# The rotary exchange of the attention projection, moved from TensorE to VectorE, with its cosines on GpSimd

**Trace summary.** How to read it: one execution, slowest core, us unless ns; L and a number is a source line. 1 busy time by engine, 2 the same in 40 slices (tenths; PEclk the granted TensorE clock), 3 DMA queues, 4 the chain that set the end, 5 groups by cost and what they waited for, 6 DMA issues and landing times.

```text
span 2225.5 us, 29914 instructions
## 1 busy us (share of the span) xinstructions
PE 2203.2 (99%) x12353; PEld 1920.6 (86%) x12353; DVE 1381.4 (62%) x1863; ACT 913.7 (41%) x1368; POOL 203.7 (9%) x313
## 2 busy tenths in 40 slices
PE   8999999999999999999999999999999999999999
PEld 7888888887888888888888898888889899999997
DVE  6988822667566564586762277655237867666754
ACT  4322212557654454342222153222126766555442
POOL 0000000000332340000000000000000034320000
PEclk9999999999999999999999999999999999999999
DMA  9776533221222222355543336565323233346864
GB/s 325 217 228 195 174 103 100 75 67 41 76 76 76 76 76 76 114 158 183 170 152 103 102 112 195 180 186 165 112 95 94 66 111 114 114 133 181 246 183 159
DMA packets 300385, 300.86 MB, mean 135 GB/s; under 512 B 9648, under 2 KB 267288, under 8 KB 300248
## 3 DMA queue, kind: packets, MB, share of 16 engines
q1 hardware_dynamic: 299648, 298.69, 43.2%
q10 hardware_dynamic: 600, 0.25, 0.0%
HBM read 297.86 MB, written 1.05 MB: 134 GB/s over the span
## 4 chain that ended last, share of the span: by engine, by line
PE 87%; DVE 5%; ACT 3%; DMA 2%; POOL 1%; SPq 1%; issue 1%; ACTq 0%; DVEq 0%
PE PS L1901 13%; PE PS L1907 13%; PE PS L1902 13%; PE PS L1887 6%; PE PS L1889 6%; PE PS L1888 6%; PE PS L1921 4%; PE PS L1926 4%; PE PS L1922 4%; DMA raw<-in_ffn_w 2%; PE PS L2451 2%; DVE WL L1184 1%; PE PS L2510 1%; PE PS L2462 1%; PE PS L2171 1%
## 5 line engine op out<-in xcount | busy, mean ns | idle before, releaser
L1184 DVE TENSOR_TENSOR WL<-raw,WH 128x1024 fp32r<-128x1024 f32 x412 | 499.6, 1249 | 347.7 <-ACT WH L718 347.0
L718 ACT CAST WH<-raw 128x1024 fp32r<-128x1024 f32 x412 | 412.3, 1047 | 383.2 <-PE PS L1889 259.6
L1901 PE MATMUL PS<-hH,WH 128*128 128x512 f32 (+1 forms) x1536 | 541.8, 363 | 0.5 <-DVE sg L1449 0.5
L1902 PE MATMUL PS<-hL,WH 128*128 128x512 f32 (+1 forms) x1536 | 538.3, 361 | 0.0
L1907 PE MATMUL PS<-hH,WL 128*128 128x512 f32 (+1 forms) x1536 | 335.4, 361 | 0.0
L1901 PEld LDWEIGHTS PS<-hH,WH 128*128 128x128 f32 x1536 | 290.0, 189 | 44.7 <-DVE sg L1449 0.9
L1902 PEld LDWEIGHTS PS<-hL,WH 128*128 128x128 f32 x1536 | 290.1, 189 | 43.9 <-issue 0.7
L1907 PEld LDWEIGHTS PS<-hH,WL 128*128 128x128 f32 x1536 | 263.9, 189 | 44.3
L1212 DVE SCALAR_TENSOR_TENSOR mraw<-mraw,cst 128x1024 f32<-128x1024 f32 x196 | 242.3, 1279 | 16.1 <-DMA mraw<-in_w_mod 15.1
L1887 PE MATMUL PS<-hidH,WH 128*128 128x512 f32 (+1 forms) x576 | 214.4, 372 | 0.0
L1888 PE MATMUL PS<-hidL,WH 128*128 128x512 f32 (+1 forms) x576 | 213.9, 371 | 0.0
(11 more groups left out here) (277 smaller groups left out, 3504.5 us busy)
## 6 DMA issues: line engine op xcount, KB each, us to landing
raw<-in_ffn_w SPq DMA_DIRECT2D x176, 512.0 KB, 5.3
mraw<-in_w_mod SPq DMA_DIRECT2D x132, 512.0 KB, 4.7
raw<-in_w_in SPq DMA_DIRECT2D x52, 1024.0 KB, 5.2
raw<-in_ffn_w SPq DMA_DIRECT2D x44, 1024.0 KB, 4.9
raw<-in_w_branch_attn SPq DMA_DIRECT2D x8, 1024.0 KB, 5.1
raw<-in_w_branch_gla SPq DMA_DIRECT2D x8, 1024.0 KB, 5.1
raw<-in_w_out SPq DMA_DIRECT2D x8, 1024.0 KB, 5.1
mfirst_b<-in_w_mod SPq DMA_DIRECT2D x8, 512.0 KB, 11.9
```

Of the source, the lines that this page charges most:

```text
L718: nc.scalar.copy(half(WH, n % 2, e, rows), half(raw, n % 2, e, rows)).then_inc(hi_ready, 1)
L1184: nc.vector.tensor_tensor(half(WL, n % 2, e, rows), half(raw, n % 2, e, rows), half(WH, n % 2, e, rows).bitcast(F32), ALU.subtract).then_i ...
L1901: mm(o, wh[:, kt, cols], rh[:, kt, 0:T], start=kt == 0, stop=False)
L1902: mm(o, wh[:, kt, cols], rl[:, kt, 0:T], start=False, stop=False)
```

**Timings so far.**

| quantity | before |
|---|---|
| median of 3 executions | 2226.77 us (2226.24 to 2226.85) |
| profiled execution, its own time | 2227.31 us |
| its span | 2225.5 us |
| TensorE matmuls busy (PE) | 2203.2 us, 99% |
| TensorE weight loads busy (PEld) | 1920.6 us, 86% |
| VectorE busy (DVE) | 1381.4 us, 62% |
| ScalarE busy (ACT) | 913.7 us, 41% |
| GpSimd busy (POOL) | 203.7 us, 9% |
| granted TensorE clock | 1.00 throughout |

**Computes.**

```python
def rotate_pairs(x, cos, sin):
    x1, x2 = jnp.split(x.astype(jnp.float32), 2, axis=-1)
    ...
    return jnp.concatenate([x1 * cos - x2 * sin, x1 * sin + x2 * cos], axis=-1)

def axial_rope(x, tabs):
    cos_r, sin_r, cos_c, sin_c = tabs
    x_row, x_col = jnp.split(x, 2, axis=-1)
    return jnp.concatenate([rotate_pairs(x_row, cos_r, sin_r), rotate_pairs(x_col, cos_c, sin_c)], axis=-1)
...
    q = axial_rope(rmsnorm(aq.reshape(B, S, ATTN_HEADS, ATTN_HEAD_DIM), q_norm_w), tabs)
    k = axial_rope(rmsnorm(ak.reshape(B, S, ATTN_KV_HEADS, ATTN_HEAD_DIM), k_norm_w), tabs)
    kc = rmsnorm(akc.reshape(B, L, ATTN_KV_HEADS, ATTN_HEAD_DIM), k_norm_w)
    y_attn = window_attention(q, k, v, kc, vc, sink)
```

**Change tried.** The columns of the query and key weights are written into WH and WL in another order, so that the two channels of a rotation pair lie on neighbouring partitions; norm weights and tables are reordered on the host to match. A VectorE shuffle within groups of 32 partitions exchanges the neighbours, in one instruction for a pair of heads, and the 20 exchange matmuls with their waits go. GpSimd multiplies by the cosines. A reordered unit is cast in halves of its rows, not of its columns, so TensorE waits for both halves before its first tile. In the attention, the casts of unit n+3 move from the end of set 0 into sets 1 and 2, the gate weights' casts move to sets 2 to 4 or behind them, and the small Exp of each pair of heads goes ahead of the second large one. The first scores now stand before the second sum of squares.

```diff
@@ -352,6 +352,16 @@
                 return t[:, par, e * UN // 2:(e + 1) * UN // 2]
             return t[:, par, :].rearrange("p (k e c) -> p e k c", k=KT, e=2)[:, e]
 
+        PAIRED_UNITS = {START[("attn_proj", l)] + j for l in range(DEPTH) for j in range(1, 6)}
+
+        def paired(t, par, kh):
+
+            return t[:, par, kh * UN // 2:(kh + 1) * UN // 2].rearrange("p (q b s) -> p q b s", b=P // 4, s=2)
+
+        def unpaired(par, kh):
+
+            return raw[:, par, kh * UN // 2:(kh + 1) * UN // 2].rearrange("p (q s b) -> p q b s", s=2, b=P // 4)
+
         def tokens(k):
 
             return T2 if k < 3 else S
...
@@ -665,6 +675,18 @@
                         pool.wait_ge(sq_add_c, adds_c(n) - ADDED + kt)
                     nc.gpsimd.tensor_tensor(sq[:, 0, S:T2], sq[:, 0, S:T2], sq[:, kt, S:T2], ALU.add).then_inc(sq_add_c, 1)
 
+            def cosines(l, j):
+
+                t = tile0 * l + 2 * (j - 1)
+                if j == 1:
+                    pool.wait_ge(qk_n, 2 * (l + 1))
+                else:
+                    pool.wait_ge(q_n, 8 * l + 2 * (j - 1))
+                if t:
+                    pool.wait_ge(qk_rot, t)
+                nc.gpsimd.tensor_tensor(qt[:, :, 0, :], rotated_buf(j)[:, :, 0:S], ropeC[:].unsqueeze(1).to_broadcast([P, 2, S]),
+                                        ALU.mult).then_inc(q_cos, 2)
+
             def sinks(l, i):
 
                 A0, kv = set0[l], SETS[l][i][0]
...
@@ -683,6 +705,8 @@
                 pool.wait_ge(hid_lo, GROUPS * (2 * l + 1))
                 nc.gpsimd.memset(gw_raw[:], 0.0).then_inc(gw_zero, 1)
                 add_squares(3 * l + 1)
+                for j in range(1, 6):
+                    cosines(l, j)
                 for i in range(len(SETS[l])):
                     sinks(l, i)
                 for h in range(GH):
...
@@ -712,6 +736,9 @@
                 if n >= 2:
                     act.wait_ge(half_done, 2 * n - 2)
                 for e in range(2) if only is None else (only,):
+                    if n in PAIRED_UNITS:
+                        nc.scalar.copy(paired(WH, n % 2, e), unpaired(n % 2, e)).then_inc(hi_ready, 1)
+                        continue
                     if e and n in PAIR_OF:
                         f, count = PAIR_OF[n]
                         act.wait_ge(gate_in[f], 16 * count)
...
@@ -923,10 +950,12 @@
                 for e in range(2):
                     act.wait_ge(at_negmax, 2 * (2 * (A0 + i) + e + 1))
                     for g in (2 * e, 2 * e + 1):
-                        nc.scalar.activation(prob[:, g, 0:nkb * P], PS[:, g, 0:nkb * P], ACT.Exp, bias=small[:, 8 + g:9 + g],
-                                             scale=head_scales(l)[:, GRP * kv + g, qb:qb + 1], accum_out=small[:, 16 + g:17 + g])
-                    act.wait_ge(at_nm, 2 * (A0 + i) + e + 1)
-                    nc.scalar.activation(small[:, 24 + 2 * e:26 + 2 * e], small[:, 12 + 2 * e:14 + 2 * e], ACT.Exp).then_inc(at_exp, 1)
+                        if g % 2:
+                            act.wait_ge(at_nm, 2 * (A0 + i) + e + 1)
+                            nc.scalar.activation(small[:, 24 + 2 * e:26 + 2 * e], small[:, 12 + 2 * e:14 + 2 * e], ACT.Exp)
+                        ins = nc.scalar.activation(prob[:, g, 0:nkb * P], PS[:, g, 0:nkb * P], ACT.Exp, bias=small[:, 8 + g:9 + g],
+                                                   scale=head_scales(l)[:, GRP * kv + g, qb:qb + 1], accum_out=small[:, 16 + g:17 + g])
+                    ins.then_inc(at_exp, 1)
                 for g in (1, 3):
                     act.wait_ge(at_rden, 2 * (A0 + i) + g // 2 + 1)
                     nc.scalar.activation(prob[:, g, 0:nkb * P], prob[:, g, 0:nkb * P], ACT.Copy,
...
@@ -952,7 +981,12 @@
                     ended = [t for t, _, end in GATE_STEPS[l][i] if end == KT]
                     if i:
                         result(i - 1)
-                    parts(i, range(nkb))
+                    parts(i, range(2))
+                    if i == 1:
+                        prep(n + 3, only=0)
+                    elif 2 <= i < 5:
+                        gate_weights(l, i - 2)
+                    parts(i, range(2, nkb))
                     if i == 0:
                         prep(n + 2, only=0)
                     for t in ended[:-1]:
...
@@ -961,16 +995,16 @@
                         exps(l, i + 1)
                     if i == 0:
                         prep(n + 2, only=1)
+                    elif i == 1:
+                        prep(n + 3, only=1)
                     for t in ended[-1:]:
                         gate_copy(l, t, 7)
-                    if i == 0:
-                        prep(n + 3)
-                    if i < 3:
-                        gate_weights(l, i)
                     if i == LR_SET[l]:
                         prep_rank(n + 4)
                 prep(n + 5)
                 result(len(sets) - 1)
+                for i in range(len(sets), 5):
+                    gate_weights(l, i - 2)
                 act.wait_ge(half_done, 2 * (n + 5))
                 nc.scalar.copy(lrT[0:2 * RANK, :], PS[0:2 * RANK, LR_BANK, :])
                 nc.scalar.copy(lrT[6 * RANK:8 * RANK, :], PS[0:2 * RANK, LR_BANK, :]).then_inc(lr_hi, 1)
...
@@ -1181,6 +1215,10 @@
                     return
                 for e in range(2) if only is None else (only,):
                     dve.wait_ge(hi_ready, 2 * n + e + 1)
+                    if n in PAIRED_UNITS:
+                        nc.vector.tensor_tensor(paired(WL, n % 2, e), unpaired(n % 2, e), paired(WH, n % 2, e).bitcast(F32),
+                                                ALU.subtract).then_inc(lo_ready, 1)
+                        continue
                     nc.vector.tensor_tensor(half(WL, n % 2, e, rows), half(raw, n % 2, e, rows),
                                             half(WH, n % 2, e, rows).bitcast(F32), ALU.subtract).then_inc(lo_ready, 1)
...
@@ -1488,31 +1526,30 @@
                         nc.vector.scalar_tensor_tensor(qn[:, e, :], PS[:, 2 + e, :], vecT[:, K_NORM + l:K_NORM + l + 1], qrs[:, e, :],
                                                        ALU.mult, ALU.mult).then_inc(qk_n, 1)
 
-                def cosines(j):
-                    for e, (t, T) in enumerate(qk_tiles(l, j)):
-                        if j == 1:
-                            dve.wait_ge(qk_n, 2 * l + e + 1)
-                        else:
-                            dve.wait_ge(q_n, 8 * l + 2 * (j - 2) + e + 1)
-                        if t >= 2:
-                            dve.wait_ge(qk_rot, t - 1)
-                        nc.vector.tensor_tensor(qt[:, e, 0, :], rotated_buf(j)[:, e, 0:S], ropeC[:], ALU.mult)
-
                 def square_sums(j):
                     dve.wait_ge(q_sq, 8 * l + 2 * (j - 1))
                     own = slice((j - 2) * qtokens(l) // 16, (j - 1) * qtokens(l) // 16)
                     nc.vector.tensor_reduce(qred[:, own], squares_buf(l, j).rearrange("p (b i) -> p b i", i=32), AX.X, ALU.add,
                                             apply_transpose=True).then_inc(q_red, 1)
 
-                def sines(j):
-                    for e, (t, T) in enumerate(qk_tiles(l, j)):
-                        dve.wait_ge(qk_swap, t + 1)
-                        nc.vector.tensor_tensor(qt[:, e, 1, :], PS[:, 2 * (j % 3) + e, 0:S], ropeS[:], ALU.mult).then_inc(qk_parts, 1)
+                def shuffled(j):
+                    t = tile0 * l + 2 * (j - 1)
+                    if j == 1:
+                        dve.wait_ge(qk_n, 2 * (l + 1))
+                    else:
+                        dve.wait_ge(q_n, 8 * l + 2 * (j - 1))
+                    if t:
+                        dve.wait_ge(qk_rot, t)
+                    nc.vector.stream_shuffle(qt[:, :, 1, :], rotated_buf(j)[:, :, 0:S], PARTNER).then_inc(qk_shuffled, 2)
+                    dve.wait_ge(qk_shuffled, t + 2)
+                    nc.vector.tensor_tensor(qt[:, :, 1, :], qt[:, :, 1, :], ropeS[:].unsqueeze(1).to_broadcast([P, 2, S]),
+                                            ALU.mult).then_inc(qk_parts, 2)
 
                 def rotated(j):
-                    for e, (t, T) in enumerate(qk_tiles(l, j)):
-                        dve.wait_ge(qk_parts, t + 1)
-                        nc.vector.tensor_tensor(rotated_buf(j)[:, e, 0:S], qt[:, e, 0, :], qt[:, e, 1, :], ALU.add).then_inc(qk_rot, 1)
+                    t = tile0 * l + 2 * (j - 1)
+                    dve.wait_ge(qk_parts, t + 2)
+                    dve.wait_ge(q_cos, t + 2)
+                    nc.vector.tensor_tensor(rotated_buf(j)[:, :, 0:S], qt[:, :, 0, :], qt[:, :, 1, :], ALU.add).then_inc(qk_rot, 2)
 
                 def low(j):
                     for e, (t, T) in enumerate(qk_tiles(l, j)):
...
@@ -1524,24 +1561,21 @@
                 prep(n + 2)
                 prep(n + 3)
                 k_normed()
-                cosines(1)
+                shuffled(1)
                 square_sums(2)
-                sines(1)
```

(83 more changed lines are left out.)

**Predicted.** TensorE was taken to bound the kernel where the change acts. Exchange 8.8, less 1.5 for layer 1's waits, plus 2.5 in attention gave 9.8 us: 2226.8 - 9.8 = 2217.0 us, 8 in 10 between 2212 and 2223.5.

**After the run.** Change in run time: +0.35%.

The changed kernel takes 2235.02 us (median of 6 executions, 2233.33 to 2235.66) against 2227.01 us before (median of 6, five of them 2226.24 to 2227.51): ratio 1.0035, 95% interval 1.0023 to 1.0046. The sixth execution before took 3396.88 us, a slow one, and the ratio leaves it out. The changed kernel is slower by 8.0 us, and the forecast was 2217.0 us with a range of 2212 to 2223.5.

The account below looks back on a forecast made before the run.

Parts of the forecast that it names:

- the wait for both halves: Layer 1: TensorE's first tile waits for both cast halves; with VectorE nearly full, about 1 to 2 of 4.4 us return.
- The exchange: TensorE's projection stream: each pair of heads' exchange costs 0.88 us; ten pairs go, saving 8.8 us.
- Layer 1's projection: VectorE, busy 11.94 of 12.00 us, is nearly a second bound; about 1 to 2 us of 4.4 return as waits.
- VectorE's work: Rotation of a pair of heads: 2.3 us before, about 2 us after, with cosines in parallel on GpSimd; hardly changes.
- The attention sets: TensorE's 5.4 us of waits before the transposes shrink by about 2 to 3 us through moved casts and earlier small Exp.
- The way to the other side: Slow strided casts or VectorE beside GpSimd: units late by 2 us (layer 1), 0.8 (layer 0); about 2232 us; slower: chance 0.05.

**Why the forecast was wrong.**

**What made the kernel slower: TensorE's wait for the second half of the first reordered unit, right behind the norm of each layer.** The change casts a reordered unit in halves of its rows, so its first tile needs both. ScalarE casts those halves 4 us apart there, as it did before the change. TensorE idled 3.98 us, its granted clock fell from 1.00 to 0.50 (2.4 to 1.2 GHz) and came back to 1.00 some 6 us after it resumed in layer 0, and the stretch from the norm to the values' copy took 28.65 us in place of 21.89 in layer 0 and 28.15 in place of 21.94 in layer 1: 13.0 us lost. With that unit alone cast in column halves the kernel took 2224.2 us and not 2235.0. With this wait alone put into the kernel before, it took 2238.6 us and not 2227.2, and the two stretches were 5.4 us longer each, 10.8 of the 13.0 us. With the casts of the changed kernel made contiguous they were 5.4 and 5.3 us longer, so the other 2.2 us come with the slower strided casts. On the clock, the Trainium skill, TensorE: Matmul & The Clock Gate, "HAM oscillation — how this bites in real kernels", tells of work that starts at the lower clock behind a wait; the trace agrees, with 0.21 us between matmul starts behind the wait and 0.12 before it.

**The step that failed** is the one that sized the wait for both halves. The forecast put it into layer 1's projection, with "about 1 to 2 us" lost out of 4.4, and had no term for the stretch behind the norm, where it cost 10.8 us in both layers. The later units, whose halves are cast one behind the other, lost nothing by this wait when it was put into the kernel before; for the first unit other work of ScalarE stands between them, and the timeline of the kernel before shows that (casts at 399.51 and 403.56 us, first tile at 400.74). The forecast also had no term for the clock behind a wait. The kernel before with nothing changed but this wait lost 5.4 us a layer where the idle time was 3.7.

**The exchange (8.8 us forecast).** The price of 0.88 us a pair was right where TensorE was the bound. In layer 0 four of the five pairs lie between the values' copy and the first gate column, 4 x 0.88 = 3.5 us, and that stretch got 3.6 us shorter. The fifth pair stood behind that gate column, and its 0.88 us went to a new wait: the first scores now follow the gate column whose bank they need, and wait 0.8 us for its copy (1.7 in layer 1).

**Layer 1's projection (2.4 to 3.4 us gained by the forecast, one pair of five counted that falls behind it) lost 4.5 us.** This is the second step that failed. VectorE was already busy 11.94 of 12 us there, and the forecast named it as nearly a second bound but made it a discount. TensorE's waits in this stretch, 0.4 us before, came to 5.7 us after the change, more than the 3.5 us of the four exchanges that left it, and part of it ran at half clock. The longest of them, 3.06 us for a cast, comes at the end of a chain:

```profile
1714.85 0.76 DVE L1543 STREAM_SHUFFLE qt<-qn 128x512 f32<-128x512 f32 x1
1715.72 0.99 DVE L1545 TENSOR_TENSOR qt<-qt,ropeS 128x512 f32<-128x512 f32 x1
...
1717.83 3.47 DVE L1219 TENSOR_TENSOR WL<-raw,WH 128x1024 fp32r<-128x1024 f32 x2
...
1718.08 2.15 POOL L687 TENSOR_TENSOR qt<-qrs,ropeC 128x512 f32<-128x512 f32 x1 [1.92 <-DVE qn L1552]
...
1724.06 0.84 ACT L896 ACTIVATE qn<-PS,vecT 128x256 f32<-128x256 f32 x2 [4.98 <-DVE kL L1559]
...
1725.92 2.46 ACT L740 CAST WH<-raw 128x1024 fp32r<-128x1024 f32 x2
...
1728.52 0.55 PE L1937 MATMUL PS<-hH,WH 128*128 128x256 f32 x1 [3.06 <-ACT WH L740]
```

This is the changed kernel's timeline. VectorE's low parts take 3.47 us beside GpSimd (2.35 before), its shuffle and sines come ahead of the keys' low parts, ScalarE waits 4.98 us for these (2.98 before), and so casts TensorE's next unit late. With the units by column halves the wait stayed at 3.2 us. That kernel took 2224.4 us. With the cosines also taken off GpSimd VectorE's instructions were back to 0.69 and 2.54 us and it took 2223.9 us. With the cosines left on GpSimd and the keys' low parts computed first it took 2224.4. Neither is a gain beyond the noise. That VectorE and ScalarE together bound this stretch is argued from these timelines and not shown by a run; which link would have to be cut first stays open.

**VectorE's work** was put at 2.3 us a pair before and about 2 after, with the cosines for nothing on GpSimd. Before it was 2.2 to 2.4 (sines 0.71 to 0.86, cosines and adds 0.75 each). After it is 0.76 + 0.99 + 0.64 = 2.4 us beside GpSimd, and a unit's subtractions beside it are 1.1 us longer. So nothing was taken off VectorE, whose busy time over the span rose from 1381.4 to 1385.8 us.

**The attention sets (2.5 us forecast) gave 5.8 us, the fifth exchange of each layer among them.** No run changed the attention alone, so this part is read from the traces. The direction was right and the size too small. TensorE's waits before the transposes fell from 5.4 to 0.6 us, nearly all of it, where the forecast left about half to the chain through the softmax. Those 4.8 us and the fifth exchange of each layer (2 x 0.88), less the new wait of 2.5 us for the gate's copy, make 4.1; the other 1.7 us were not traced to one wait, though the idle time of the weight loads of these transposes fell as well, from 10.6 to 4.2 us.

**The way to the other side** that the forecast named, 2232 us by slow strided casts or GpSimd, came near the measured time by luck. It put 2 us on each unit of layer 1 and 0.8 on each of layer 0, but layer 0's projection got 3.6 us shorter, and with the casts made contiguous the kernel still took 2233.9 us.

**What to carry to other kernels.**

When a change makes a consumer wait for the whole of something that it took in halves, look up each place where the halves are produced and what stands between them. The steady state may lose nothing (within 0.01 us in the projections of the kernel before, with this wait put in) while one place behind a norm loses 5.4 us a layer.

Price an idle stretch of TensorE with the granted clock behind it, not by the wait alone. And work taken off an engine where another one is as busy may come back as waits: from the values' copy to the end of the attention layer 1 took 106.9 us before and 109.2 with all units cast by columns, with five exchanges less. No run took the exchanges away without adding work elsewhere.

**What the runs showed of the hardware.**

- A wait of 3.98 us of TensorE was followed by 5.9 us at a granted clock of 0.50; the whole cost in that stretch was 6.8 us, and the wait and half the time at half clock make 6.9. In the kernel before with the wait put in, 3.7 us were followed by 3.4 us at half clock: 3.7 + 1.7 = 5.4 us, as measured. In layer 1's projection a wait of 3.06 us was followed by clocks of 0.54 and 0.61 in two slices of 2 us. A wait of 2.62 us there, in the changed kernel with contiguous casts, was followed by 0.50 too; the wait of 1.56 us left the clock at 1.00.
- VectorE's products of two SBUF operands slow down beside a GpSimd product: 128x512 from 0.69 to 0.99 us, a unit's two reordered subtractions from 2.46 to 3.47 us (2.35 contiguous, before). The GpSimd product itself took 1.30 us beside the shuffle and the sines and 1.31 to 2.15 us where it started during a subtraction, the longer the more of that was left (1.59 us with 0.44 us left, 2.15 with 1.0). Of the two subtractions the one that had started before the GpSimd product kept its 1.25 us, and the second took 2.30 us, its end 1.1 us after the GpSimd product's. The shuffle, which has one SBUF operand, took 0.72 to 0.77 us in either case. The Trainium skill, SBUF — State Buffer, "Who interferes with whom", states that a VectorE instruction with two SBUF inputs contends with a GpSimd instruction that reads SBUF, and one with at most one, outside the two-port modes, does not; the trace agrees in both halves, and with the cosines off GpSimd the sines took 0.69 us.
- A ScalarE cast of 128x1024 that reads with a stride of 32 elements took 1.24 to 1.32 us, a contiguous one 1.03 to 1.07.
